# Sample rows of B and C spread to all partitions by a DRAM round trip, in a hybrid SSD and MoE layer

### What is the reference?

```python
def step(h, inp):                       # a sample row has one step: cum[:, -1] = dt * A
    x_c, dt_c, B_c, C_c = inp
    ...
    h = h * jnp.exp(cum[:, -1])[..., None, None] + jnp.einsum('bsgn,bsgr,bsgrp->bgrpn', B_c, w_end, x_c)
    return h, y
# for a sample row: h_new = exp(dt A) h0 + dt x (outer) B ;  y = C . h_new + d_skip x
# 8 groups, each with its own B and C row of 128 per sample row
```

### What was edited?

The diagonal products and the matmuls of ones go. TensorE transposes the 8 sample columns of B and C into bank 7 after step 5; ScalarE copies them to SBUF (8 partitions x 256); GpSimd's queue stores them to DRAM and loads the B rows back with every partition reading the same 4 KB, and the C rows into the same tile once VectorE has used B. `add_states` moves from chunk 2 to chunk 3 and `read_states` from chunk 3 to chunk 4; the weight split of unit 4 moves from chunk 3 to chunk 2. VectorE reads the rows in SBUF instead of PSUM. A semaphore of the preparation before the turns is merged with another one.

```diff
-            def diag_turn(g, x):
+            def spread_rows(g, x):
 
                 if x:
-                    pool.wait_ge(sbc_ready, g * 2 + 1)
+                    pool.wait_ge(sbc_used, g * 2 + 1)
                 else:
-                    pool.wait_ge(silu_done, g * 8 + 8)
-                pool.tensor_tensor(diag, widen(ident, 1, NS), widen(proc[2 + x][:, SEQ:TOK], 2, N),
-                                   ALU.mult).then_inc(diag_ready, 1)
+                    pool.wait_ge(bc_copied, g + 1)
+                    pool.dma_start(bc_dram[g].rearrange("x b n -> b x n"), bc_rows).then_inc(bc_stored, 16)
+                    pool.wait_ge(bc_stored, g * 16 + 16)
+                    if g:
+                        pool.wait_ge(sbc_used, g * 2)
+                pool.dma_start(bc_f, bc_dram[g, x].rearrange("b n -> (b n)").partition_broadcast(P)).then_inc(bc_landed, 16)
...
             for g in range(1, GROUPS + 1):
-                diag_turn(g - 1, 0)
-                diag_turn(g - 1, 1)
+                spread_rows(g - 1, 0)
+                spread_rows(g - 1, 1)
...
+                    if ssd and s == 5:
+                        act.wait_ge(bc_turned, gp + 1)
+                        if gp:
+                            act.wait_ge(bc_stored, gp * 16)
+                        act.activation(bc_rows, bank7[0:NS, 0:2 * N].rearrange("p (x n) -> p x n", x=2),
+                                       ACT.Copy).then_inc(bc_copied, 1)
...
             def add_states(g):
 
-                dve.wait_ge(sbc_ready, g * 2 + 1)
+                dve.wait_ge(bc_landed, g * 32 + 16)
                 st.settle()
-                st.did(dve.tensor_tensor(tmp, spread_bc, widen(dtx[:, 0, :], 2, N), ALU.mult))
+                st.did(dve.tensor_tensor(tmp, bc, widen(dtx[:, 0, :], 2, N), ALU.mult))
...
             def read_states(g):
 
                 dve.wait_ge(hs_ready, g + 1)
-                dve.wait_ge(sbc_ready, g * 2 + 2)
-                st.did(dve.tensor_tensor(tmp, hs[:, :, 0, :], spread_bc, ALU.mult))
+                dve.wait_ge(bc_landed, g * 32 + 32)
+                st.did(dve.tensor_tensor(tmp, hs[:, :, 0, :], bc, ALU.mult))
...
+                    if c in (0, 2, 5):
+                        low(g + 1, (2, 0, 3, 0, 0, 5)[c])
                     if c == 2:
+                        low(g + 1, 4)
+                    if c == 3:
                         add_states(g)
-                    if c == 3:
+                    if c == 4:
                         read_states(g)
-                    if c in (0, 2, 3, 5):
-                        low(g + 1, (2, 0, 3, 4, 0, 5)[c])
...
-                def spread_rows(x):
-                    pe.wait_ge(diag_ready, gp * 2 + (x + 1))
-                    for h in range(2):
-                        last = pe.matmul(pair[:, 512 * h:512 * h + 512], ones, diag_f[:, 512 * h:512 * h + 512],
-                                         start=True, stop=True)
-                    last.then_inc(sbc_ready, 1)
+                def turn_bc():
+                    pe.wait_ge(silu_done, gp * 8 + 8)
+                    for x in range(2):
+                        last = pe.transpose(bank7[0:NS, x * N:(x + 1) * N], proc[2 + x][:, SEQ:TOK], ident)
+                    last.then_inc(bc_turned, 1)
...
+                    if s == 5:
+                        turn_bc()
...
-                    if s == 6:
-                        pe.wait_ge(tail_copied, gp + 1)
-                        spread_rows(0)
-                    if s == 8:
-                        pe.wait_ge(sbc_used, gp * 2 + 1)
-                        spread_rows(1)
                     if s == 16:
                         rms(7)
-                        pe.wait_ge(sbc_used, gp * 2 + 2)
+                        pe.wait_ge(tail_copied, gp + 1)
```

More of the change, by code:

```diff
@@ L152, in build @@
         yb_dram = nc.dram_tensor("yb_dram", (2 * GROUPS, P, TOK), F32, kind="Internal").ap()
+        bc_dram = nc.dram_tensor("bc_dram", (GROUPS, 2, NS, N), F32, kind="Internal").ap()
         rows_dram = nc.dram_tensor("rows_dram", (2 * TOK, D), F32, kind="Internal").ap()
@@ L244, in build @@
         tmp = r1.take(NS * N).rearrange("p (b n) -> p b n", b=NS)
-        diag_f = r1.take(NS * N)
-        diag = diag_f.rearrange("p (b n) -> p b n", b=NS)
-        pstate = diag_f[:, 0:2 * N]
+        bc_f = r1.take(NS * N)
+        bc = bc_f.rearrange("p (b n) -> p b n", b=NS)
+        pstate = bc_f[:, 0:2 * N]
         cumb = [r1.take(4 * P)]
@@ L262, in build @@
         dtx = r1.take(2 * NS).rearrange("p (j b) -> p j b", j=2)
-        tail = r1.take(4 * P)[0:11]
+        tail_f = r1.take(4 * P)
+        tail = tail_f[0:11]
+        bc_rows = tail_f[32:32 + NS, 0:2 * N].rearrange("p (x n) -> p x n", x=2)
         u_hi = u_hi_f[:, :].rearrange("p (k t) -> p k t", k=KD)
@@ L383, in build @@
         cum_done, wend_ready = sem("cum_done"), sem("wend_ready")
-        spread_ready, spread_done, dt_ready = sem("spread_ready"), sem("spread_done"), sem("dt_ready")
+        dt_ready = sem("dt_ready")
         w_landed = [sem(f"w_landed{u}") for u in range(6)]
@@ L396, in build @@
         rms_ready, rs_ready, normed = sem("rms_ready"), sem("rs_ready"), sem("normed")
-        diag_ready, sbc_ready, sbc_used = sem("diag_ready"), sem("sbc_ready"), sem("sbc_used")
+        bc_turned, bc_copied, bc_stored = sem("bc_turned"), sem("bc_copied"), sem("bc_stored")
+        bc_landed, sbc_used = sem("bc_landed"), sem("sbc_used")
         hs_ready, hs_stored, h0_landed = sem("hs_ready"), sem("hs_stored"), sem("h0_landed")
@@ L1476, in _ @@
             dve.tensor_tensor(spr[:, 1], widen(das, 1, NS),
-                              widen(ident[0:NS, 0:NS], 2, HEADS), ALU.mult).then_inc(spread_ready, 1)
+                              widen(ident[0:NS, 0:NS], 2, HEADS), ALU.mult).then_inc(dta_ready, 1)
             dve.wait_ge(wend_ready, 1)
             st.did(dve.tensor_tensor(wend, wend, dt_g, ALU.mult))
-            dve.wait_ge(spread_done, 1)
+            dve.wait_ge(cum_done, 2)
             dve.wait_ge(wend_ready, 2)
@@ L1589, in apply @@
                 last.then_inc(normed, 1)
-            spread_bc = pair[:, :].rearrange("p (b n) -> p b n", b=NS)
             def decay_states(g):
@@ L1609, in add_states @@
                 st.settle()
-                dve.tensor_tensor(tmp, spread_bc, widen(dtx[:, 1, :], 2, N), ALU.mult).then_inc(sbc_used, 1)
+                dve.tensor_tensor(tmp, bc, widen(dtx[:, 1, :], 2, N), ALU.mult).then_inc(sbc_used, 1)
                 dve.wait_ge(sbc_used, g * 2 + 1)
@@ L1621, in read_states @@
                 st.settle()
-                dve.tensor_tensor(tmp, hs[:, :, 1, :], spread_bc, ALU.mult).then_inc(sbc_used, 1)
+                dve.tensor_tensor(tmp, hs[:, :, 1, :], bc, ALU.mult).then_inc(sbc_used, 1)
                 dve.wait_ge(sbc_used, g * 2 + 2)
@@ L2235, in _ @@
                 if s == 13:
-                    pe.wait_ge(spread_ready, 1)
-                    pe.matmul(bank7, ones[0:NS, :], spread, start=True, stop=True).then_inc(spread_done, 1)
+                    pe.wait_ge(dta_ready, 3)
+                    pe.matmul(bank7, ones[0:NS, :], spread, start=True, stop=True).then_inc(cum_done, 1)
                     mod_piece(15)
```

### What does the profiler show before the change?

How to read it: one execution, slowest core, us unless ns; L and a number is a source line. 1 busy time by engine, 2 the same in 40 slices (tenths; PEclk the granted TensorE clock), 3 DMA queues, 4 the chain that set the end, 5 groups by cost and what they waited for, 6 DMA issues and landing times.

```text
span 2561.8 us, 33615 instructions
## 1 busy us (share of the span) xinstructions
PE 2373.9 (93%) x13472; PEld 2032.9 (79%) x13472; DVE 1693.4 (66%) x2654; ACT 1219.7 (48%) x1517; POOL 357.9 (14%) x261
## 2 busy tenths in 40 slices
PE   4999999999999997899999999999659999999975
PEld 3979888898888887899999988855348888888852
DVE  5269889898898883342333211156758888988869
ACT  2336766866767764332000000000138778887850
POOL 1200000000000000001434411100002222222210
PEclk8899999999999998899999999999769999999987
DMA  9272233224323415544111131131349999999963
GB/s 337 98 274 63 81 89 100 78 66 114 90 63 85 119 34 173 151 132 128 45 50 50 42 116 39 27 103 66 118 155 367 378 380 382 379 385 379 368 226 149
DMA packets 284750, 414.99 MB, mean 162 GB/s; under 512 B 18573, under 2 KB 207765, under 8 KB 281485
## 3 DMA queue, kind: packets, MB, share of 16 engines
q1 hardware_dynamic: 261618, 362.19, 41.7%
q0 software_dynamic: 14048, 34.39, 3.6%
q10 hardware_dynamic: 8928, 16.26, 2.2%
HBM read 382.08 MB, written 48.14 MB: 168 GB/s over the span
## 4 chain that ended last, share of the span: by engine, by line
PE 61%; DVE 28%; ACT 5%; issue 3%; DMA 2%; SPq 0%; ACTq 0%; POOLq 0%; POOL 0%; DVEq 0%
PE bank L2121 6%; PE bank L2123 6%; PE bank L2122 6%; PE bank L2356 5%; PE bank L2402 5%; PE bank L2404 4%; PE bank L2403 4%; PE bank L2288 4%; DVE arena L1511 4%; PE bank L2263 2%; PE bank L2264 2%; PE bank L2265 2%; DVE arena L1533 2%; PE bank L2420 2%; PE bank L2423 2%
## 5 line engine op out<-in xcount | busy, mean ns | idle before, releaser
L2121 PE MATMUL bank<-u_hi,w_pairs 128*128 128x344 f32 x1344 | 448.8, 334 | 1.4 <-DVE u_lo L1413 1.4
L2122 PE MATMUL bank<-u_lo,w_pairs 128*128 128x344 f32 x1344 | 432.1, 322 | 0.0
L2123 PE MATMUL bank<-u_hi,w_pairs 128*128 128x344 f32 x1344 | 432.0, 321 | 0.0
L1847 DVE TENSOR_TENSOR we_parts<-u_whole,we_parts 128x2048 fp32r<-128x2048 f32 x129 | 295.8, 2293 | 63.0 <-ACT we_parts L1243 61.5
L2121 PEld LDWEIGHTS bank<-u_hi,w_pairs 128*128 128x128 f32 x1344 | 256.2, 191 | 12.2 <-issue 10.5
L1243 ACT ACTIVATE we_parts<-u_whole 128x2048 fp32r<-128x2048 f32 x129 | 247.5, 1919 | 37.7 <-PE bank L2420 24.7
L2122 PEld LDWEIGHTS bank<-u_lo,w_pairs 128*128 128x128 f32 x1344 | 255.7, 190 | 3.8 <-issue 3.8
L2123 PEld LDWEIGHTS bank<-u_hi,w_pairs 128*128 128x128 f32 x1344 | 255.2, 190 | 0.0
L2402 PE MATMUL bank<-we_parts,x_parts 128*128 128x512 f32 x512 | 213.8, 418 | 3.7 <-DVE we_parts L1847 1.9
L2404 PE MATMUL bank<-we_parts,x_parts 128*128 128x512 f32 x512 | 201.6, 394 | 0.0
L2403 PE MATMUL bank<-we_parts,x_parts 128*128 128x512 f32 x512 | 201.3, 393 | 0.0
(11 more groups left out here) (378 smaller groups left out, 5298.4 us busy)
## 6 DMA issues: line engine op xcount, KB each, us to landing
u_whole<-in_w_moe_dram SPq DMA_DIRECT2D x128, 1024.0 KB, 7.6
arena<-in_w_moe_dram SPq DMA_DIRECT2D x64, 1024.0 KB, 7.7
arena<-in_w_in_dram SPq DMA_DIRECT2D x88, 512.0 KB, 6.5
arena<-in_w_ada_dram SPq DMA_DIRECT2D x24, 1024.0 KB, 7.1
arena<-in_w_ssm_out_dram SPq DMA_DIRECT2D x48, 512.0 KB, 3.9
arena<-cum_dram ACTq DMA_DIRECT2D x62, 256.0 KB, 3.2
yb_dram<-arena POOLq DMA_DIRECT2D x8, 1032.0 KB, 5.2
arena<-yb_dram SPq DMA_DIRECT2D x6, 1376.0 KB, 8.6
```

Source lines behind the costliest of these rows:

```text
L1847: dve.tensor_tensor(w_los[v], wraw[slot], w_his[v].bitcast(F32), ALU.subtract).then_inc(wlo_ready, 1)
L2121: pe.matmul(out, hi[:, k, :], u_hi[:, k, at], start=(k == 0), stop=False)
L2122: pe.matmul(out, hi[:, k, :], u_lo[:, k, at], start=False, stop=False)
L2123: last = pe.matmul(out, lo[:, k, :], u_hi[:, k, at], start=False, stop=(k == KD - 1))
```

### How long did it take before?

| what | value |
|---|---|
| time, median of 3 runs | 2562.43 us (2561.87 to 2563.5) |
| profiled execution: its span | 2561.8 us |
| busy over the span: TensorE (PE), VectorE (DVE), ScalarE (ACT), GpSimd (POOL) | 93%, 66%, 48%, 14% |
| turn of one group, 602 to 704 us: PE, DVE, ACT, POOL busy | 96.65, 90.18, 73.94, 4.55 us of 102 |
| granted TensorE clock in that turn | 1.00 |
| DMA engines' mean busy share in that turn | 0.32 |
| VectorE product of 128x2048 elsewhere in the kernel (L1847), mean of 129 | 2.293 us |
| four L1533 in a row in the chunks that GpSimd does not work in | 0.79 to 0.80 us |

### Did it help?

Run time stayed within half a per cent, up by 0.22%.

The changed kernel takes 2568.13 us (median of 13 runs, 2564.47 to 2571.16) against 2562.38 us (13 runs): a ratio of 1.0022, with a 95% interval of 1.0014 to 1.003. It is slower by 0.2%, where a gain of 0.9% was forecast. The profiled execution has a span of 2567.3 us.

A forecast was written before the change was run, and what follows sets the result against it. TensorE and VectorE were both taken to be near their limit in the eight turns: about 3.1 us saved on both, less about 0.4, gives 2.7 x 8 = 22 us, so 2540 us, 8 in 10 between 2524 and 2556.

The forecast's parts named there:

- the price of the transposes: TensorE's list, each turn: two small transposes come in; four like them cost 0.6 us, leaving a net saving of about 3.4.
- both TensorE and VectorE had to be relieved: Eight group turns: both engines are near their limit, so only a saving on both shortens a turn.
- GpSimd's products were to cost VectorE 3.1 us a turn: VectorE's instructions beside GpSimd's two diagonal products are stretched; without the products VectorE gains 1.7 + 1.4 = 3.1 us a turn.
- the matmuls of ones 3.75: TensorE, each turn: the ones matmuls go, which took 22.5 us in six turns, 3.75 a turn.
- the four subtractions beside GpSimd: VectorE, each turn: four instructions take 2.16 us beside a GpSimd product, usually 0.80; a gain of 1.4 us without it.
- the 0.80 of the forecast: VectorE: the usual time in us of the four instructions that take 2.16 beside a GpSimd product.
- the 0.4 us a turn taken off for a stall and the crowded chunk: Chunk 4, each turn: about 0.4 us lost to a stall on the C load and to a convolution now standing there.
- The 0 to 1.5 us set aside for them: Chunk 4: expected stall on the 512 KB load of the C rows, with about 6 us of VectorE work before it.
- the 10 us landing of the way to the slower side: C load lands 10 us after issue, stalling VectorE 4 us a turn: 7 us more, 2570 us; chance of slower 0.06.
- The hope that the regrouped work would also remove TensorE's waits, for 5 us a turn: Group turns: if VectorE's regrouped work also removes TensorE's waits, the turn could give 5 us.

### Why was the prediction wrong?

The forecast was 2540 us, from 2.7 us saved in each of eight turns; the changed kernel took 2568.13 us, against 2562.38 before. The main cause of the measured outcome is a wait that the change puts into TensorE's list. The transposes of the B and C columns stand in step 5, ahead of the outputs of chunk 2, and need the silu of these columns, which ScalarE ends 2.85 us, in the mean, after TensorE has come to them: 22.8 us of waiting in eight turns. In seven of the turns the granted clock of TensorE then fell from 1.00 to 0.50, for some 3 us or about twice as long. With the transposes moved one step later, and nothing else, the kernel took 2539.07 us instead of 2568.13, 0.9911 of the kernel before instead of 1.0022. Of the loss of 28 to 29 us, 12 to 13 were the half-clock stretches: with the wait left in place but filled with useless matmuls the kernel took 2555.18 us, 0.9977 of the kernel before. The other 16 go with the dead time.

The step of the prediction that failed is the price of the transposes. They were counted as "two small transposes", by the 0.6 us that four like them take: the duration of the instruction without the wait in front of it. Before the change GpSimd did this waiting, with nothing else to do: its first product waited 18.04 us for the same silu in the turn of the earlier trace rows. TensorE's first work that hung on it, through that product, were the matmuls of ones in step 6; in that turn they began at 609.35 us, 4.4 us after GpSimd had begun that product, and TensorE had not stood still before them. The term for the transposes, 0.3 us in the sum, came with 3.6 us a turn (29 / 8) that stood at nothing, more than the 2.7 us that all the rest was to save: 2.7 - 3.6 is a loss of 0.9 us a turn or 7 us, and the measured one is 6.

Point by point, the rest:

- That both TensorE and VectorE had to be relieved was right. With GpSimd's products put back as useless work, the kernel with the transposes moved went from 2539.07 to 2561.92 us; with the matmuls of ones put back instead, to 2565.11 us. Either alone takes the whole gain of 21 us.
- The sizes were nearly right. GpSimd's products were to cost VectorE 3.1 us a turn, and putting them back cost 22.9 / 8 = 2.9; the matmuls of ones 3.75, and putting them back cost 26.0 / 8 = 3.3. One term was a little large: the four subtractions beside GpSimd gain 2.16 - 0.87 = 1.3 us when both are read in the timeline, not 1.4; the 0.80 of the forecast comes from another view. The kernel without the misplaced wait took 2539.07 us, next to the forecast 2540, but that it is so close is partly luck: the 0.4 us a turn taken off for a stall and the crowded chunk was not met as a stall.
- The DMA round trip brought no stall. The loads landed 4.0 us after their issue, in the median. In the turn after 604 us the load of C was issued at 630.64 us and VectorE used the rows at 637.05 us, and before neither use of the rows did VectorE sit idle in any turn. The 0 to 1.5 us set aside for them, and the 10 us landing of the way to the slower side, did not come about.
- Moving the uses one chunk later cost nothing where it was tried by itself: done alone in the kernel before it took 2559.85 us, 0.9997 (0.9987 to 1.0006) of it. TensorE waited longer before the RMS sum (13.8 instead of 5.6 us) and less before the outputs (17.6 instead of 27.0 us).
- The hope that the regrouped work would also remove TensorE's waits, for 5 us a turn, did not come about: before the state product and the RMS sum TensorE waited 27.0 + 5.6 = 32.6 us before the change, and 18.1 + 18.5 = 36.6 us in the kernel with the transposes moved.

That GpSimd's product and VectorE's instruction beside it get in each other's way is shown by three durations of the product of 128x2048: 4.00 us with it, 2.28 without it, 4.00 with it put back. The Trainium skill, "SBUF — State Buffer", section "Who interferes with whom", says that a VectorE instruction with two inputs in SBUF shares a read interface with a GpSimd instruction that reads SBUF, and that the one that comes second is blocked; by that rule, the traces agree: 1.7 us of the 1.89 us of the GpSimd product are added to the VectorE product.

### What carries over to other kernels?

When work moves to another engine, its wait moves with it. For each instruction that is put into a busy engine's list, look up in the profile when its last input is ready and what stands behind it in that list; here a place one projection step later in the list was worth 28 us. Where two engines are both near their limit, as here, look for a saving on both: either one alone was worth nothing in this kernel. A wait that grows says little by itself until the time has been measured: with the uses alone moved, one grew from 5.6 to 13.8 us, and the kernel was no slower.

### What did the runs show of the hardware that had not been expected?

In the changed kernel a wait of 2.0 us on TensorE, from 604.9 to 606.9 us, was followed by some 3 us at a granted clock of 0.50, so that the waits before the transposes cost more than their length: over eight turns they sum to 22.8 us, and they cost 28 to 29 us, 12 to 13 of them by the clock. In a run with 18 useless matmuls put into this wait in each turn the clock stayed at 1.00 there, and the kernel was 13 us faster.

The length of a wait alone does not tell whether the clock falls. In the changed kernel a longer one, of 2.60 us, ended at 567.97 us, and the clock stayed at 1.00 (the timeline of TensorE with start and duration in us and the wait in brackets; then windows of 2 us with PE busy us, number of instructions, granted clock, DMA share, GB/s):

```profile
567.97 0.71 PE L2190 MATMUL bank<-arena 128*128 128x128 f32 x4 [2.60 <-ACT arena L1050]
```

```profile
565.00:567.00 2.00, 0.36 (x3) 1.00 0.00 0
567.00:569.00 2.00, 1.03 (x8) 1.00 0.00 0
569.00:571.00 2.00, 2.00 (x15) 1.00 0.00 0
```

In the kernel before, two waits of 2.06 us, which ended at 581.60 and 681.48 us, went either way: 0.50 after the first, 1.00 after the second. What decides between them stays open here.

A VectorE product of 128x256 beside a GpSimd product took 1.72 us instead of 0.43; the stretch (1.3 us) goes by what is left of the GpSimd product, which ran from 610.00 to 611.90 us, and not by the size of the VectorE product, which began at 610.46 us. In the turn of the earlier trace rows it was the same with the two others: 1.7 us more with 1.85 us of the GpSimd product left, and 1.3 us more with 1.5 us left.
